# A hybrid attention and convolution layer: eleven subtractions of GpSimd on VectorE

### What is the reference?

```python
xn = rms_norm(h, norm_g)
proj = jnp.einsum('bsd,de->bse', xn, w_in)
q, k, v, g_attn, b_gate, c_gate, h_in, g_conv = jnp.split(proj, offs, axis=-1)
q, k = partial_rope(q, pos), partial_rope(k, pos)
attn = sliding_window_sink_attention(q, k, v, sinks)       # window 128, 8 query heads, 2 key heads
y_attn = attn * jax.nn.silu(g_attn)
y_conv = b_gate * causal_short_conv(c_gate * h_in, conv_w) # 3 taps
y_conv = y_conv * jax.nn.silu(g_conv)
mix = jnp.concatenate([y_attn, y_conv], axis=-1)
h = h + jnp.einsum('bse,ed->bsd', mix, w_out)
return rms_norm(h, final_g)
```

### What was edited?

GpSimd's four weight subtractions become VectorE's, each in the slot in which VectorE makes the other low parts (three items ahead). GpSimd's seven subtractions for the mix become VectorE's, in the places at which it made the eighth; of those the one for a B item moves behind the one for an A item. The semaphores are counted anew. ScalarE, TensorE and the loads are as before.

```diff
-LO_BY_POOL = [11, 12, 14, 15]
-MIX_LO_BY_POOL = 7
 ...
         def lo_done(j):
-            if j in LO_BY_POOL:
-                return w_lo_pool, LO_BY_POOL.index(j) + 1
-            return w_lo, j + 1 - len([i for i in LO_BY_POOL if i < j])
+            return w_lo, j + 1
 
         def mix_lo_ready(tile):
-            i = MADE_AT[tile]
-            return (mix_lo_pool, i + 1) if i < MIX_LO_BY_POOL else (mix_lo_done, i + 1 - MIX_LO_BY_POOL)
+            return mix_lo_done, MADE_AT[tile] + 1
 ...  (GpSimd)
-                if s + LO_AHEAD in LO_BY_POOL:
-                    split_w(s + LO_AHEAD)
                 if s in TURN_SLOT:
                     triangles(TURN_SLOT.index(s))
-                if item_at(s - 3, "BA") is not None and MADE.index(ITEMS[s - 3]) < MIX_LO_BY_POOL:
-                    low_mix(s - 3)
-            pool.wait_ge(mix_lo_done, KT - MIX_LO_BY_POOL)
+            pool.wait_ge(mix_lo_done, KT)
 ...  (VectorE)
                 if item_at(s - 1, "B") is not None:
                     times_b(s - 1)
-                if item_at(s - 2, "B") is not None and MADE.index(ITEMS[s - 2]) >= MIX_LO_BY_POOL:
-                    low_mix(s - 2)
                 if s in QK_SLOT:
                     maxima(QK_SLOT.index(s))
-                if item_at(s - 3, "A") is not None and MADE.index(ITEMS[s - 3]) >= MIX_LO_BY_POOL:
+                if item_at(s - 3, "A") is not None:
                     low_mix(s - 3)
+                if item_at(s - 2, "B") is not None:
+                    low_mix(s - 2)
 ...
-                if RAW <= s + LO_AHEAD < N and s + LO_AHEAD not in LO_BY_POOL:
+                if RAW <= s + LO_AHEAD < N:
                     split_w(s + LO_AHEAD)
```

More of the change, by code:

```diff
@@ L257, in hybrid_layer @@
         zeroed = sem("zeroed")
-        w_lo_pool = sem("w_lo_pool")
-        mix_lo_pool = sem("mix_lo_pool")
         w_lo_piece = sem("w_lo_piece")
@@ L472, in add_o @@
                 pool.tensor_tensor(dst, dst, o_own[:, un % 2], ALU.add).then_inc(o_added, 1)
[L474 to L483, removed]
             for s in range(N):
```

### Where does the old version spend its time?

How to read it: one execution, slowest core, us unless ns; L and a number is a source line. 1 busy time by engine, 2 the same in 40 slices (tenths; PEclk the granted TensorE clock), 3 DMA queues, 4 the chain that set the end, 5 groups by cost and what they waited for, 6 DMA issues and landing times.

```text
span 149.7 us, 2756 instructions; the slowest of 8 cores (141.2 to 149.7 us)
## 1 busy us (share of the span) xinstructions
PE 126.4 (84%) x832; PEld 120.5 (81%) x832; DVE 111.9 (75%) x175; ACT 86.3 (58%) x189; POOL 65.2 (44%) x64
## 2 busy tenths in 40 slices
PE   5846669988999407996999999999999999999930
PEld 5846669987999307996999999999999898888820
DVE  1369999976699999999698889879946966601651
ACT  4466558266586067673993999957659633001351
POOL 3139948702409900292039282798953530000430
PEclk9999999999999965988888888888888888888875
DMA  2799995999999440407044242546561400000033
GB/s 76 188 226 304 241 289 154 262 316 289 334 291 366 130 160 0 138 15 247 28 142 145 93 140 76 172 139 206 168 218 64 142 0 0 0 4 0 0 140 140
DMA packets 12623, 22.61 MB, mean 151 GB/s; under 512 B 1472, under 2 KB 7872, under 8 KB 12608
## 3 DMA queue, kind: packets, MB, share of 16 engines
q1 hardware_dynamic: 12464, 22.43, 48.5%
q10 hardware_dynamic: 144, 0.00, 0.1%
HBM read 21.38 MB, written 1.05 MB: 150 GB/s over the span
## 4 chain that ended last, share of the span: by engine, by line
PE 48%; DVE 12%; issue 11%; DMA 11%; SPq 7%; ACT 5%; POOL 2%; ACTq 1%; POOLq 0%; DVEq 0%
PE ps_proj L1036 26%; DMA w_raw<-in_w_items 11%; PE ps_s L1113 8%; PE ps_t L1113 4%; SPq L366 3%; PE ps_o L1105 3%; PE ps_r L1113 2%; PE ps_o L1113 2%; SPq L361 2%; DVE k_st L773 2%; SPq L367 2%; DVE x_lo L727 2%; ACT w_split L524 1%; PE ps_s L1079 1%; PE ps_t L1091 1%
## 5 line engine op out<-in xcount | busy, mean ns | idle before, releaser
L1036 PE MATMUL ps_proj<-x_hi,w_split 128*128 128x256 f32 (+2 forms) x320 | 68.1, 306 | 1.7 <-DVE y L852 1.1
L1036 PEld LDWEIGHTS ps_proj<-x_hi,w_split 128*128 128x128 f32 x320 | 56.8, 212 | 2.2 <-issue 2.1
L1036 PE MATMUL ps_proj<-x_lo,w_split 128*128 128x256 f32 (+2 forms) x160 | 48.6, 304 | 0.0
L524 ACT ACTIVATE w_split<-w_raw 128x1024 fp32r<-128x1024 f32 x30 | 31.6, 1054 | 7.9 <-DMA w_raw<-in_w_items 6.4
L719 DVE TENSOR_TENSOR w_split<-w_raw,w_split 128x1024 fp32r<-128x1024 f32 x26 | 35.0, 1354 | 1.5 <-ACT w_split L524 1.4
L1036 PEld LDWEIGHTS ps_proj<-x_lo,w_split 128*128 128x128 f32 x160 | 33.9, 212 | 0.2
L449 POOL TENSOR_TENSOR y<-y,r_all 128x256 f32<-128x256 f32 x4 | 5.5, 1371 | 23.7 <-DVE y L825 23.7
L1017 PE MATMUL ps_proj<-x_hi,w_split 128*128 128x256 f32 x48 | 10.5, 293 | 6.2 <-DVE w_split L732 6.2
L1017 PEld LDWEIGHTS ps_proj<-x_hi,w_split 128*128 128x128 f32 x48 | 8.1, 190 | 7.1 <-issue 7.0
L1079 PE MATMUL ps_s<-k_st,q_st 128*128 128x256 f32 x32 | 5.8, 337 | 6.7 <-DVE q_st L780 6.7
L1079 PEld LDWEIGHTS ps_s<-k_st,q_st 128*128 128x128 f32 x32 | 5.2, 247 | 6.9 <-issue 6.9
(11 more groups left out here) (137 smaller groups left out, 272.6 us busy)
## 6 DMA issues: line engine op xcount, KB each, us to landing
w_raw<-in_w_items SPq DMA_DIRECT2D x30, 512.0 KB, 4.5
w_raw<-in_w_items SPq DMA_DIRECT2D x7, 256.0 KB, 5.8
x<-in_x_t SPq DMA_DIRECT2D x8, 128.0 KB, 5.5
x<-in_x_own SPq DMA_DIRECT2D x1, 1024.0 KB, 10.3
out<-x SPq DMA_DIRECT2D x3, 256.0 KB, 2.3
x<-in_x_t SPq DMA_DIRECT2D x1, 512.0 KB, 9.3
x<-in_g_final SPq DMA_DIRECT2D x1, 512.0 KB, 11.7
rope_t<-in_rope SPq DMA_DIRECT2D x1, 384.0 KB, 9.9
```

The source lines that it names most:

```text
L524: act.activation(w_split[:, j % SPLIT, 0], w_raw[:, j % RAW], ACT.Copy).then_inc(w_hi, 1)
L1036: mm = pe.matmul(bank(j), w_split[:, j % SPLIT, w, k * P:(k + 1) * P], (x_hi, x_lo)[v][:, k, W - n:], start=k == 0 and i == 0, stop=k == K ...
```

### How fast was the old version?

| | |
|---|---|
| three runs | 147.68, 147.44, 146.68 us; median 147.44 |
| the profiled execution | span 149.7 us on the slowest core (core 2), all cores 141.2 to 149.7 |
| TensorE busy | 126.4 us (84%) |
| VectorE busy | 111.9 us (75%) |
| ScalarE busy | 86.3 us (58%) |
| GpSimd busy | 65.2 us (44%) |
| granted TensorE clock, mean | core 2: 0.860; cores 0, 1, 6, 7: 0.955 to 0.971 |

### What happened to the run time?

New time over old: 0.974, so faster.

| | before | after |
|---|---|---|
| runs, us | 147.68, 147.44, 147.04, 146.68 | 143.79, 143.71, 143.66, 142.61 |
| median, us | 147.24 | 143.69 |
| ratio, 95% interval | | 0.974 (0.969 to 0.979) |
| profiled execution: slowest core | core 2, 149.7, clock 0.860 | core 6, 142.3, clock 0.943 |
| its VectorE / GpSimd busy, us | 111.9 / 65.2 | 108.7 / 46.0 |

The time fell by 3.6 us. VectorE has taken on eleven operations and is busy 3.2 us less.

A forecast was written before the change was run, and what follows sets the result against it. TensorE, gapless from 71 us to the end of the projections, bounds the kernel by how early it gets there; gaining about 4.2 us and giving back 0.3 makes 147.44 - 3.9 = 143.5 us, 8 in 10 between 141.6 and 146.2.

The forecast's parts named there:

- The main cause: Before the first scores: GpSimd's weight subtractions delay VectorE, whose low parts of the queries TensorE awaits for 6.71 us.
- 3.1 us gained on VectorE ahead of the first scores: Ahead of TensorE's long wait at 57.08, VectorE gets back 4.4 us and takes on one split of 1.2.
- Another 1.8 gained by the next wait, of which TensorE can take 1.1, its wait there: Just before 70.9 us, VectorE gets back 4.3 for two more splits, 2.5; TensorE's wait can return 1.1.
- The cap: At the wait just before 70.9 us, TensorE can take only 1.1 us of VectorE's 1.8 gained.
- Nothing behind 71 us matters, as TensorE runs there without a gap: From 71 us to the projections' end, TensorE is gapless at clock 0.81; VectorE and GpSimd don't matter while they have slack.
- 0.3 us given back by the mix subtractions: Seven mix_lo operations of about 0.4 us, in a VectorE busy 13.06 of 15 us, wait for ScalarE: 0.3 lost.
- The waits that were named: The mix_lo operations wait for ScalarE in the middle of VectorE's order; 0.3 us given back.
- The sum: Whole kernel: TensorE gains about 4.2 us, 0.3 is given back, so 147.44 - 3.9 = 143.5 us.
- The strongest way to slower: Behind 71 us, VectorE at 87% makes TensorE wait for banks and low weights, 5 us lost, 149.0; slower by over 1%: 0.06.

The follow-up runs named there:

- GpSimd's affine selects of 128x512: Against the changed kernel, four unused 128x512 selects added on GpSimd at each of the four old subtraction places: 145.72 us, beside 145.63 for the kernel before.

### Why was the prediction right, and where it was not?

Forecast 143.5 us, measured 143.69. The main cause is the one named: a 128x1024 subtraction on GpSimd shut VectorE out of the memory for its 2.4 to 2.6 us, where VectorE needs 1.22 for the same work, and TensorE was waiting for VectorE: 5.8 to 7.6 us before the first scores in the kernel before, 1.1 to 3.1 in the changed one. What shows it: the four weight subtractions moved alone made cores at like clock 4.75 us faster (142.65 to 137.9); the seven for the mix moved alone brought nothing (151.47 us for 151.72, and cores at a mean clock of 0.93 or more were 1.25 us slower); and with four useless subtractions put back on GpSimd beside the finished change the cores took 147.15 us for 138.9, with VectorE's stalls of 5.38, 2.25 and 2.54 us back in their places. The Trainium skill, page "SBUF — State Buffer", section "Who interferes with whom", has a VectorE instruction with two inputs in this memory contend with a GpSimd instruction that reads it, and calls what they contend for an exclusive lock. The trace agrees: two 64x384 operations that take 1.11 us undisturbed take 5.38 beside two GpSimd subtractions of together 5.20.

Point by point:

- *3.1 us gained on VectorE ahead of the first scores.* Right. VectorE's way from the key operations to the low part of Q1, on which the scores wait, fell from 9.47 to 6.34 us.
- *Another 1.8 gained by the next wait, of which TensorE can take 1.1, its wait there.* The first number was right (1.96 measured). The cap held on some cores only. In the profile of the kernel with the weight subtractions moved alone, TensorE needed 16.24 to 16.36 us from the start of the first scores to the start of the third on three cores, where the four cores at a mean clock of 0.93 or more of the kernel before needed 17.19 to 17.27: 0.9 gained, as the cap has it. On the other five it needed 15.25 to 15.41: 1.8 to 2.0 gained. On the three the first scores ran at a granted clock of 0.50 (1.2 GHz), as before; on core 6 of the five, at 1.00 (2.4 GHz), TensorE reached the wait early and it is still there, 1.11 us, so that all that VectorE saved counted. The lines are core 0 of the kernel before, then core 0 and core 6 with the weight subtractions moved, and last the first scores of those two as stretches, with the granted clock third from the end:

```profile
56.84 2.05 PE L1079 MATMUL ps_s<-k_st,q_st 128*128 128x256 f32 x8 [6.23 <-DVE q_st L780]
...
74.03 1.12 PE L1079 MATMUL ps_s<-k_st,q_st 128*128 128x256 f32 x8
```

```profile
54.70 2.04 PE L1079 MATMUL ps_s<-k_st,q_st 128*128 128x256 f32 x8 [4.34 <-DVE q_st L780]
...
70.94 1.11 PE L1079 MATMUL ps_s<-k_st,q_st 128*128 128x256 f32 x8
```

```profile
52.63 1.19 PE L1079 MATMUL ps_s<-k_st,q_st 128*128 128x256 f32 x8 [3.28 <-DVE q_st L780]
...
64.50 0.36 PE L1036 MATMUL ps_proj<-x_hi,w_split 128*128 128x256 f32 x1 [1.11 <-DVE y L852]
...
67.88 1.12 PE L1079 MATMUL ps_s<-k_st,q_st 128*128 128x256 f32 x8
```

```profile
54.70:56.75 2.05, 2.05 (x9) 2.05 (x10) 2.05 (x6) 0.72 (x2) 0.00 (x0) 0.50 0.14 18
52.63:53.82 1.19, 1.19 (x10) 1.19 (x11) 1.19 (x4) 0.00 (x0) 0.00 (x0) 1.00 0.00 0
```

- *Nothing behind 71 us matters, as TensorE runs there without a gap.* This is the step that failed. It was read off the slowest core of one profile, whose granted clock there was 0.81. At 1.00 in the same execution TensorE isn't full and VectorE is nearly so, and TensorE waits for it; the busy times of 90 to 105 us in the kernel before, core 0, and the wait in them:

```profile
90.00:105.00 15.00, 13.77 (x108) 13.25 (x108) 13.95 (x22) 13.07 (x33) 11.25 (x12) 1.00 0.42 141
```

```profile
97.82 0.36 PE L1036 MATMUL ps_proj<-x_hi,w_split 128*128 128x258 f32 x1 [1.23 <-DVE y L852]
```

- *0.3 us given back by the mix subtractions.* 1.25 on cores at a clock of 0.93 or more, and nothing on those at 0.88 or less (149.15 for 149.2), which is what the failed step would say for them alone. The waits that were named, for ScalarE's high part in the middle of VectorE's order, are in the trace of the changed kernel: 0.53, 1.45 and 0.32 us; TensorE has a new wait of 0.6 to 0.8 us for VectorE on five of eight cores. That these waits make up the 1.25 is not shown.
- *The sum.* 3.1 + 1.1 - 0.3 = 3.9 was forecast. The account by cores at high clock is 4.75 - 1.25 = 3.5. A second gain sized too small and a give-back sized too small nearly cancelled, and that is luck. So is some of the rest: the 147.24 us before and the 143.69 after are of slowest cores at unlike clocks (0.860 and 0.943 in the two profiles), and cores at like clock gained about 3 us on that chip.
- *A term that was missing: TensorE's clock behind the wait.* The eight matmuls of the first scores took 2.04 or 2.05 us on every core before. With the weight subtractions moved alone they took 1.19 us on two cores, behind waits of 2.80 and 3.28 us, and 1.33 to 2.05 on the others, behind waits of 3.10 to 4.34. The length of the wait alone does not say which: 3.34 us went with 2.05. On the cores with 2.05 the second stretch gained 0.9 us and on the others 1.8 to 2.0, so about 1 us of a core's gain goes with it; which cores get it these runs don't settle.
- *The strongest way to slower, VectorE too full and 149 us.* It did not come, though a small form of it is the 1.25 above. VectorE got less busy, 108.7 us for 111.9, since the stalls had been counted as work. Its 5 us had no working, and added to the forecast's 143.5 they make 148.5, not 149.0.

### What carries over to other kernels?

Before giving elementwise work to GpSimd, or when some is there, look in the timeline for small VectorE operations that take as long as a GpSimd one beside them: a 128x4 operation of 2.23 us, 0.16 when undisturbed, is a wait that is booked as work. Price a GpSimd operation by the time that it denies VectorE (here 4.27 us for two subtractions that VectorE does in 2.45), and keep such operations out of stretches in which TensorE waits for VectorE. And read the slack behind a change on cores at both clocks, since what is hidden on a core whose TensorE is slowed shows on one whose TensorE is not.

### What did the runs show of the hardware?

- GpSimd's affine selects of 128x512 and VectorE's subtractions slow each other a little at a time: 0.63 us the shortest select and 0.84 the mean of sixteen beside VectorE, while VectorE's 128x1024 subtraction went from 1.22 to 1.54. I had expected at most 1.5 us in all from the sixteen; it was 3.85.
- Not every VectorE operation is late beside a GpSimd one. In the same trace the low part of V, which reads one of its inputs from PSUM, took 0.54 us during a row of eight selects, for 0.55 in the changed kernel, and the subtraction just ahead of it, with both inputs in SBUF, 1.54 for 1.23.
- The cores of one die don't share a clock: in the profile before, cores 0 and 1 had 0.968 and 0.958, cores 2 and 3 of the same die 0.860 and 0.864, and were 4.4 to 8.5 us longer; from 90 to 105 us the first two stood at 1.00 and the other two at 0.81. A chip whose cores were mostly near 0.86 gave 151.72 us for the kernel before, one whose cores were mostly above 0.93 gave 145.63.
